# Moving the low-part subtractions of the differential-attention phase from VectorE to GpSimd

**Profiler page.** One profiled execution on the slowest core, in us unless ns is written; L12 is line 12 of the kernel. 1 busy time (PEld: TensorE's weight loads), 2 busy tenths in 40 slices (PEclk: granted clock), 3 DMA queues, 4 the chain that ended last, 5 costly groups with the idle time before them and its releaser, 6 DMA issues. The chain is left out here.

```text
span 939.3 us, 19197 instructions
## 1 busy us (share of the span) xinstructions
PE 828.5 (88%) x7748; PEld 701.6 (75%) x7748; DVE 592.3 (63%) x1366; ACT 433.0 (46%) x974; POOL 112.1 (12%) x101
## 2 busy tenths in 40 slices
PE   3999999968899897679899968999999999449997
PEld 3899887756777786468678856988888888438885
DVE  4931111227989998355549956878888788574552
ACT  5620111114665655355333316777777777521221
POOL 0233000001000000111054200101010010141220
PEclk9999999988999999699989987999999999859999
DMA  7220226052323221611253124000040000312441
GB/s 270 96 113 1 79 90 167 23 137 79 114 62 108 71 88 45 152 59 44 61 133 113 58 77 107 3 1 3 2 181 2 3 1 3 109 50 89 133 137 45
DMA packets 31943, 73.04 MB, mean 78 GB/s; under 512 B 5104, under 2 KB 13680, under 8 KB 30832
## 3 DMA queue, kind: packets, MB, share of 16 engines
q1 hardware_dynamic: 31856, 71.83, 24.5%
HBM read 55.57 MB, written 16.25 MB: 76 GB/s over the span
## 5 line engine op out<-in xcount | busy, mean ns | idle before, releaser
L1635 DVE SCALAR_TENSOR_TENSOR n_probsT_low<-n_turned,n_probsT_high 128x512 f16<-128x512 f32 (+3 forms) x192 | 94.5, 520 | 15.4 <-ACT n_probsT_high L1585 12.7
L1575 ACT ACTIVATE n_probs<-n_probs,n_negated_max 128x640 f32<-128x640 f32 (+7 forms) x128 | 94.0, 734 | 18.7 <-DVE n_negated_max L1626 17.7
L1585 ACT ACTIVATE n_probsT_high<-n_turned 128x512 f16<-128x512 f32 (+3 forms) x192 | 81.3, 457 | 45.5 <-PE n_turned L639 43.2
L1690 PE MATMUL n_scores<-n_keys_high,stacks 128*128 128x256 f32 (+2 forms) x192 | 78.5, 409 | 10.4 <-DVE n_keys_low L1612 8.4
L639 PE MATMUL n_turned<-identity,n_probs 128*128 128x128 f32 x528 | 81.7, 279 | 0.1
L639 PEld LDWEIGHTS n_turned<-identity,n_probs 128*128 128x128 f32 x528 | 61.1, 142 | 6.8 <-issue 3.2
L1626 DVE CUSTOM_DVE_ANT_0 n_probs<-n_scores,n_bias_full 128x1024 f32<-128x1024 f32 (+3 forms) x64 | 48.3, 755 | 23.8 <-PE n_scores L1694 23.7
L1691 PE MATMUL n_scores<-n_keys_low,stacks 128*128 128x256 f32 (+2 forms) x192 | 63.0, 335 | 0.0
L562 PE MATMUL nat<-stacks,xT_high 128*128 128x256 f32 (+1 forms) x192 | 55.2, 287 | 3.3 <-DVE stacks L444 2.9
L178 PE MATMUL a_projected<-xT_high,w_high 128*128 128x512 f32 x128 | 51.6, 403 | 3.3 <-PEq L236 3.3
L563 PE MATMUL nat<-stacks,xT_high 128*128 128x256 f32 (+1 forms) x192 | 54.4, 283 | 0.0
(11 more groups left out here) (261 smaller groups left out, 2470.9 us busy)
## 6 DMA issues: line engine op xcount, KB each, us to landing
w_raw<-in_w_feat SPq DMA_DIRECT2D x23, 512.0 KB, 4.0
features<-staged SPq DMA_DIRECT2D x30, 256.0 KB, 2.4
a_raw<-features SPq DMA_DIRECT2D x42, 128.0 KB, 2.7
branches_b_c<-in_x SPq DMA_DIRECT2D x8, 512.0 KB, 5.0
silu_gates<-staged SPq DMA_DIRECT2D x16, 256.0 KB, 2.0
s_raw<-features SPq DMA_DIRECT2D x16, 256.0 KB, 4.1
w_out_raw<-in_w_out SPq DMA_DIRECT2D x4, 1024.0 KB, 8.6
o_gatesT<-silu_gates SPq DMA_DIRECT2D x8, 512.0 KB, 5.1
```

The source lines that it names most:

```text
L1575: nc.scalar.activation(pr[:, n % PS, 0:w], pr[:, n % PS, 0:w], ACT.Exp, scale=-1.0, bias=nmax[:, hb % 4, qt:qt + 1], accum_out=sums[:, hb ...
L1585: nc.scalar.activation(pth[:, g % GS, 0:k, :], tp[g % TS][:, 0:k, :], ACT.Copy, scale=PSCALE).then_inc(t_high, 1)
L1635: nc.vector.scalar_tensor_tensor(out=ptl[:, g % GS, 0:k, :], in0=tp[g % TS][:, 0:k, :], scalar=PSCALE, in1=pth[:, g % GS, 0:k, :], op0=ALU ...
L1690: nc.tensor.matmul(out, q, kh[:, br, keys], start=True, stop=False)
```

**Starting point.**

| what | value |
|---|---|
| time, median of 3 runs | 943.31 us (941.17 to 943.82) |
| the profiled execution | 941.17 us |
| its span in the profile | 939.3 us, so 1.9 us lie around it |
| PE busy over the span | 828.5 us, 88% |
| DVE busy | 592.3 us, 63% |
| ACT busy | 433.0 us, 46% |
| POOL busy | 112.1 us, 12% |

**Reference program.**

```python
h = rmsnorm(x, norm_w) @ w_in                     # columns for all mixers
def probs(qb, kk):
    sc = einsum('bqhd,bkhd->bhqk', qb, kk) * scale + bias      # ALiBi bias
    return softmax(where(valid, sc, NEG), axis=-1)             # causal
a = probs(q1b, k1) - lam * probs(q2b, k2)         # two softmax maps per head
oa = einsum('bhqk,bkhd->bqhd', a, v)              # 4 heads, head_dim 64
...
return x + concatenate([ya, yb, yc], axis=-1) @ w_out
```

**Patch.** The 14 subtractions that VectorE ran for the chunks (8) and for the keys of the second to fourth head (6) go to GpSimd. The first chunk's stands behind the two key stacks that GpSimd had. The others are in a loop over the units: a chunk's low part at `n % 4 == 1`, up to `n` = 25, and a key stack at `pos` 2 and 4. VectorE keeps the query stacks.

```diff
@@ Filler
-    def split_low_on_vector(self, dve, j):
-        if not self.has(j):
-            return
-        s = (self.first + j) % 2
-        dve.wait_ge(self.sig.high, self.splits + j)
-        self.nc.vector.tensor_tensor(self.ring.lo[:, s, :, :], self.ring.raw[:, :, :],
-                                     self.ring.hi[:, s, :, :].bitcast(F32), ALU.subtract).then_inc(self.sig.low, 1)
@@ diff_phase, vector
-            def stack_keys(j):
-                h, m = j // LOADS, j % LOADS // 2
-                dve.wait_ge(stack_high, j + 1)
-                low = ks[2 * A_QK:K, 2 * (h % 2) + m, :]
-                nc.vector.tensor_tensor(low, raw_of(j)[2 * A_QK:K, :], low.bitcast(F32), ALU.subtract).then_inc(k_ready, 1)
...
             stack(0)
             stack(2)
-            fill.split_low_on_vector(dve, 1)
...
                 if pos in range(1, LOADS, 2) and h + 1 < A_H:
                     stack(LOADS * (h + 1) + pos - 1)
-                if pos in (2, 4) and h + 1 < A_H:
-                    stack_keys(LOADS * (h + 1) + pos - 1)
-                if n >= 1 and split_at(n - 1):
-                    fill.split_low_on_vector(dve, split_at(n - 1))
@@ diff_phase, gpsimd
             stack(1)
             stack(3)
+            fill.split_low(pool, 1)
+            for n in range(UN):
+                h, pos = n // NT, n % NT
+                if split_at(n):
+                    fill.split_low(pool, split_at(n))
+                if pos in (2, 4) and h + 1 < A_H:
+                    stack(LOADS * (h + 1) + pos - 1)
```

**Forecast.** VectorE and TensorE both stood near full, the mix on their loop. Holds less relief gave +2.9 us per head, +8.7 for three, +1.9 in the last: +10.6 on the 943.3 median, 954 us, range 944.5 to 962.

**Outcome.** New time over old: 1.0161, so slower.

| | before | changed |
|---|---|---|
| median, us | 942.6 (941.2 to 943.8, 4 runs) | 957.7 (956.2 to 960.1, 4 runs) |
| ratio, 95% interval | | 1.0161 [1.0137, 1.0184] |

The change makes the kernel 15.1 us slower. The forecast was 954, with a range of 944.5 to 962: the direction and the range held, the forecast's +10.6 us was 4.5 too small. What gave the forecast its sign, GpSimd's hold on VectorE's mixes, is there. What costs the 4.5 us is mostly a term that it had not: TensorE's clock. The profiled execution of the changed kernel took 960.75 us, 3 over its median, with a span of 959.0, so rows are compared place by place, not by span.

A forecast was written before the change was run, and what follows sets the result against it.

The forecast's parts named there:

- GpSimd's hold on VectorE's mixes: Diff phase: a GpSimd subtraction stops VectorE's mix until it ends; 2.2 us at pos 1, 1.2 at each key stack.
- relief: Diff phase, first three heads: VectorE's queue 4.9 us lighter per head, giving back 2.4 us (range 1.5 to 2.5).

**What to carry to other kernels.**

The idle GpSimd was no spare capacity for VectorE's work here, because both worked on SBUF. In a kernel like this one, look for what VectorE runs at the moment the moved instruction is released, and price the collision at GpSimd's full length if that is on the path. Where the move is wanted, release GpSimd ahead of VectorE instructions with an operand in PSUM, or cut it into short pieces; here either took the 15 us back. Expect less relief than the work that leaves VectorE: here 1.4 us of 4.9, since the rest turned into waiting. A stall of 2 us on TensorE can cost more than itself, so a new wait is to be priced together with the clock behind it.

**What the runs showed that I had not expected.**

- An instruction on 128 x 2 elements (L830) is held as long as one on 128 x 896 (L832): 2.11 us for 0.16, and 3.25 for 1.15.
- TensorE's clock fell behind stalls of 2.1 us: 4.1 us on top of 8.4 us of stalls, and nine matmuls a head that nobody uses took 3.6 us off it again.
- GpSimd subtractions cut into four pieces cost the kernel some 14 us less than whole ones, although GpSimd itself takes longer for them.
